# Modulation blocks split into high and low rows on VectorE and summed by one-pass products

## The diff under test

In 17 of the 24 blocks the partial sums are multiplied as one-pass float32r products in place of plain float32 ones. The two columns of `csil` are doubled, so each product also leaves copies in rows 32g+2 and 32g+3. VectorE copies the bank rounded to `ada_r`, and then overwrites `ada_r` with the bank plus `C_LOW` times `ada_r` (`C_LOW` is -1 in the copied rows and 0 elsewhere), which leaves the low parts in the copied rows; `C_BOTH` sums high and low rows. ScalarE's copies in the ConvFFN and attention go to VectorE where they feed such a product. Four opening blocks and the three blocks whose copy stands in `out_act` keep the old way (`whole`). Around this the opening's first two tiles are reordered, with fillers (`warm`), the first head's turn moves from tile 1 to tile 2, two waits move later, and some GpSimd subtractions are split in four.

```diff
@@ values
-        ada_o = sb("ada_o", [P, 512])
+        with ExitStack() as whole:
+            ada_o = sb("ada_o", [P, 512], F32, whole)
+        ada_r = sb("ada_r", [P, 512], F32R)
+        sel_r = sb("sel_r", [P, 2], F32R)
...
@@ TensorE
-            def ada_turn(par, copied):
+            def ada_turn(par, copied, whole=False):
                 pe.wait_ge(ada_copied, copied)
+                rows, to = (ada_o, sel) if whole else (ada_r, sel_r[:])
                 for f in range(4):
                     mm = nc.tensor.matmul(ps[:, 4 + par, 2 * f:2 * f + 2],
-                                          ada_o[:, f * P:(f + 1) * P], sel, start=True, stop=True)
+                                          rows[:, f * P:(f + 1) * P], to, start=True, stop=True)
-            def gate_turn(par, copied):
+            def gate_turn(par, copied, whole=False):
                 pe.wait_ge(ada_copied, copied)
+                rows, to = (ada_o, sel) if whole else (ada_r, sel_r[:])
                 for s in range(2):
-                    mm = nc.tensor.matmul(ps[:, 4 + par + s, :], sel[:, s:s + 1].to_broadcast([P, P]), ada_o[:],
+                    mm = nc.tensor.matmul(ps[:, 4 + par + s, :], to[:, s:s + 1].to_broadcast([P, P]), rows[:],
                                           start=True, stop=True)
+            def warm(n, bank):
+                for _ in range(n):
+                    nc.tensor.transpose(ps[:, bank, 0:P], ident, ident)
...
             ada_first(1, range(4, KT))
-            ada_turn(0, 2)
+            warm(4, 0)
+            ada_turn(0, 2, True)
+            warm(10, 0)
...
             def opening(b):
-                first_pair(b, 0, 0, range(0, 4))
+                first_high(b, 0, range(0, 4))
                 ada_first(2)
-                first_pair(b, 0, 1, range(0, 2))
-                ada_turn(0, 3)
-                first_pair(b, 0, 1, range(2, 4))
+                first_low(b, 0, range(0, 4))
+                ada_turn(0, 3, True)
+                first_high(b, 1, range(0, 4))
                 ada_first(3)
-                ada_turn(0, 4)
+                first_low(b, 1, range(0, 4))
+                ada_turn(0, 4, True)
...
-                    if j == 1:
+                    if j == (2 if first_head else 1):
                         turn(0, adas + 1)
...
-                pe.wait_ge(qk_evac, 4 * h + 4)
+                pe.wait_ge(qk_evac, 4 * h + 3)
...
+                            if proj == 0 and t == 2:
+                                pe.wait_ge(qk_evac, 4 * h + 4)
...
                                     if mode and q == 0 and w == 1:
-                                        (gate_turn if mode == GATE else ada_turn)(0, ada0 + i + 1)
+                                        (gate_turn if mode == GATE else ada_turn)(0, ada0 + i + 1, first)
...
-            pe.wait_ge(av_evac, 3)
             for u in range(KVH, UNITS + 1):
...
+                if u == KVH + 1:
+                    pe.wait_ge(av_evac, 3)
@@ ScalarE
+            nc.scalar.activation(csil[:, :, 2:4], cvec, ACT.Silu)
             nc.scalar.activation(csil[:, :, 0:2], cvec, ACT.Silu).then_inc(csil_ready, 1)
...
-                            if mode == GATE and part > 0:
-                                ada_copy(b, 0, i, 4)
...
-                                    if mode == TURN and q == 0 and w == 0:
-                                        ada_copy(b, 0, i, 4)
...
             for j in range(10):
...
-                if j == 2:
-                    ada_copy(b, 4, 0, 4)
...
-                if u in (0, 2, 3):
-                    av_copy((0, None, 1, 2)[u])
+                if u in (0, 2, 4):
+                    av_copy(u // 2)
@@ GpSimd
-            lo(SEG["ret0"], 0, 0)
+            lo(SEG["ret0"], 0, 0, 4)
...
-                        lo(SEG["att"], j + RING, 0)
+                        lo(SEG["att"], j + RING, 0, 4 if j >= 8 else 1)
@@ VectorE
-                V.tensor_copy(ada_o[:], ps[:, 4 + par, :]).then_inc(ada_copied, 1)
+                if b is None:
+                    V.tensor_copy(ada_o[:], ps[:, 4 + par, :]).then_inc(ada_copied, 1)
+                    return
+                V.tensor_copy(ada_r[:], ps[:, 4 + par, :])
+                dve.drain()
+                V.scalar_tensor_tensor(out=ada_r[:], in0=ada_r[:].bitcast(F32), scalar=cst[:, C_LOW:C_LOW + 1],
+                                       in1=ps[:, 4 + par, :], op0=ALU.mult, op1=ALU.add).then_inc(ada_copied, 1)
...
                                 for w in range(2):
+                                    if q == 0 and w == 1 and (mode == TURN or mode == GATE and part > 0):
+                                        ada_copy(b, 0, i, 0)
...
             for j in range(10):
+                if j == 4:
+                    ada_copy(SEG["att"], 4, 0, 0)
                 if j in (1, 4):
                     gate_add(0, ATT_ADA + 1 + (j == 4), 2, slice(512 * (j == 4), 512 * (j == 4) + 512))
```

More of the change, by code:

```diff
@@ L50 @@
 C_ID, C_SEL, C_ZF, C_ZB = 0, 128, 130, 131
-C_W = 132
+C_BOTH, C_LOW = 132, 134
+C_W = 135
 V_C, V_ADAB, V_NORM, V_DEC, V_SINK = 0, 16, 80, 112, 120
@@ L412, in first_pair @@
                 ts = PART_TOKENS[part]
[L413 to L427, removed]
                 for k in ks:
@@ L440, in first_pair, with first_high, first_low @@
                             mm.then_inc(chunk_done, 1)
+            def first_high(b, part, ks):
+                slots = [weights(b, w, 0) for w in range(2)]
+                pe.wait_ge(hhi_done, half_at(0, PART_TOKENS[part][-1], ks[0] // 4) + 1)
+                for k in ks:
+                    for w, s in enumerate(slots):
+                        for wt in (w_h, w_l):
+                            nc.tensor.matmul(ps[:, 2 * w + part, 0:width(part)], wt[:, s, k * P:(k + 1) * P],
+                                             h_h[:, k, lo_hi(part)], start=(k == 0 and wt is w_h), stop=False)
+            def first_low(b, part, ks):
+                wait_lo(pe, 0, PART_TOKENS[part], ks[0] // 4)
+                for k in ks:
+                    for w in range(2):
+                        s, _ = b.split(w, 0)
+                        mm = nc.tensor.matmul(ps[:, 2 * w + part, 0:width(part)], w_h[:, s, k * P:(k + 1) * P],
+                                              h_l[:, k, lo_hi(part)], start=False, stop=(k == KT - 1))
+                        if k == KT - 1 and part == 1:
+                            mm.then_inc(chunk_done, 1)
+            def warm(n, bank):
+                for _ in range(n):
+                    nc.tensor.transpose(ps[:, bank, 0:P], ident, ident)
             def norm_turn(n, t, hks=(0, 1)):
@@ L613, in _ @@
             norm_turn(0, 0, (0,))
-            ada_turn(0, 1)
+            ada_turn(0, 1, True)
             norm_turn(0, 1, (0,))
@@ L623, in opening @@
             def opening(b):
-                first_pair(b, 0, 0, range(0, 4))
+                first_high(b, 0, range(0, 4))
                 ada_first(2)
-                first_pair(b, 0, 1, range(0, 2))
-                ada_turn(0, 3)
-                first_pair(b, 0, 1, range(2, 4))
+                first_low(b, 0, range(0, 4))
+                ada_turn(0, 3, True)
+                first_high(b, 1, range(0, 4))
                 ada_first(3)
-                ada_turn(0, 4)
+                first_low(b, 1, range(0, 4))
+                ada_turn(0, 4, True)
                 for t in range(TT):
                     norm_turn(0, t, (1,))
-                first_pair(b, 0, 0, range(4, KT))
-                first_pair(b, 0, 1, range(4, KT))
+                for part in range(2):
+                    first_high(b, part, range(4, KT))
+                    first_low(b, part, range(4, KT))
             def head(b, h, first_head):
@@ L891, in _ @@
             first_tiles(b, 2, 6, ATT_ADA)
-            gate_turn(0, ATT_ADA + 1)
+            gate_turn(0, ATT_ADA + 1, True)
             for j in range(2, 10):
@@ L1412, in _, with lo @@
         def _(pool):
-            def lo(b, j, i):
+            def lo(b, j, i, parts=1):
                 s, _ = b.chunk(b.at[j], i)
@@ L1417, in lo @@
                 pool.wait_ge(hi_ready[r], n)
-                nc.gpsimd.tensor_tensor(w_l[:, r, :], raw[:, s, :], w_h[:, r, :].bitcast(F32),
-                                        ALU.subtract).then_inc(raw_used[s], 1)
+                for x in range(parts):
+                    at = slice(x * CH // parts, (x + 1) * CH // parts)
+                    op = nc.gpsimd.tensor_tensor(w_l[:, r, at], raw[:, s, at], w_h[:, r, at].bitcast(F32),
+                                                 ALU.subtract)
+                op.then_inc(raw_used[s], 1)
             nc.gpsimd.memset(small[:, 95:96], EPS).then_inc(eps_set, 1)
@@ L1649, in final @@
                                        op0=ALU.mult, op1=ALU.mult).then_inc(y_ready, 1)
+            dve.wait_ge(const_in, 16)
+            V.tensor_copy(sel_r[:], cst[:, C_BOTH:C_BOTH + 2])
```

(5 more changed lines are left out.)

## The program it belongs to

```python
def adaln(cvec, w, b):                       # w is 1024 x 6144, two vectors
    m = jax.nn.silu(cvec) @ w + b
    return jnp.split(m, N_MOD, axis=-1)

def modulate(x, g, shift, scale):
    return rmsnorm(x, g) * (1.0 + scale) + shift
...
    mc, ml = adaln(c_ctx, ada_w[l], ada_b[l]), adaln(c, ada_w[l], ada_b[l])
    hc, hl = modulate(xc, norm_mix[l], mc[0], mc[1]), modulate(xl, norm_mix[l], ml[0], ml[1])
    ...                                      # mixer: retention or attention
    xc, xl = xc + mc[2] * yc, xl + ml[2] * yl
    hc, hl = modulate(xc, norm_ffn[l], mc[3], mc[4]), modulate(xl, norm_ffn[l], ml[3], ml[4])
    xc = xc + mc[5] * conv_ffn(hc, ffn_w_in[l], ffn_conv_w[l], ffn_conv_b[l], ffn_w_out[l])
    ...                                      # the same for xl with ml[5]
```

## Baseline

| what | before |
|---|---|
| median of 3 runs | 2018.0 us (2017.71 to 2018.42) |
| profiled execution, its own time | 2017.24 us |
| its span | 2015.5 us |
| TensorE busy (PE) | 1968.9 us, 98% |
| VectorE (DVE), ScalarE (ACT), GpSimd (POOL) busy | 1023.5, 658.6, 781.5 us |
| granted TensorE clock, mean | 0.995 of full speed |
| `ada_o` copy on VectorE (L1581), on ScalarE (L1266) | 12 of 0.69 us, 12 of 0.60 us |
| gaps of TensorE before a turn at 22.46, 42.23 and 57.08 us | 0.80, 0.81, 0.84 us |
| TensorE waits at L970 for VectorE's copy (`pT`, L1924) | 8.9 us in 12 waits, the longest 4.0 |
| TensorE idle before `norm_turn` at 27.03 us | 3.52 us, VectorE (L1563) |

### Its profile

One profiled execution on the slowest core, in us unless ns is written; L12 is line 12 of the kernel. 1 busy time (PEld: TensorE's weight loads), 2 busy tenths in 40 slices (PEclk: granted clock), 3 DMA queues, 4 the chain that ended last, 5 costly groups with the idle time before them and its releaser, 6 DMA issues.

```text
span 2015.5 us, 28286 instructions
## 1 busy us (share of the span) xinstructions
PE 1968.9 (98%) x10544; PEld 1654.1 (82%) x10544; DVE 1023.5 (51%) x1434; ACT 658.6 (33%) x1233; POOL 781.5 (39%) x534
## 2 busy tenths in 40 slices
PE   7999999999999999999999999998999999999998
PEld 4787888788788878888888898885578998998996
DVE  3423430442353057662675475765635773674575
ACT  6332223213222225331232234335545231232232
POOL 4343333234333325433223334446865333333332
PEclk9999999999999999999999999999999999999999
DMA  8421332232133213432432221510013322222221
GB/s 341 174 73 63 126 112 91 101 115 73 63 126 115 74 42 116 157 115 74 156 123 96 74 83 63 186 63 6 1 53 126 122 69 81 75 72 84 74 73 53
DMA packets 53557, 195.70 MB, mean 97 GB/s; under 512 B 5969, under 2 KB 7377, under 8 KB 52433
## 3 DMA queue, kind: packets, MB, share of 16 engines
q1 hardware_dynamic: 48096, 174.68, 25.4%
q10 hardware_dynamic: 5360, 19.65, 2.6%
HBM read 187.23 MB, written 7.08 MB: 96 GB/s over the span
## 4 chain that ended last, share of the span: by engine, by line
PE 88%; DVE 3%; issue 3%; POOL 2%; ACT 2%; DVEq 1%; DMA 1%; POOLq 0%; SPq 0%; ACTq 0%
PE ps L544 20%; PE ps L499 19%; PE ps L514 16%; PE ps L492 7%; PE ps L480 5%; PE ps L493 4%; PE ps L730 3%; PE ps L759 2%; PE ps L576 2%; PE ps L494 1%; PE ps L433 1%; DVE front L1563 1%; ACT pr L1352 1%; POOL pr L1536 1%; PE ps L948 1%
## 5 line engine op out<-in xcount | busy, mean ns | idle before, releaser
L1418 POOL TENSOR_TENSOR w_l<-raw,w_h 128x1024 fp32r<-128x1024 f32 x231 | 569.2, 2467 | 1016.6 <-ACT w_h L1053 1016.6
L1053 ACT CAST w_h<-raw 128x1024 fp32r<-128x1024 f32 x232 | 245.2, 1058 | 523.4 <-PE ps L544 270.8
L499 PE MATMUL ps<-hx,w_h 128*128 128x384 f32 x1472 | 375.3, 335 | 0.0
L514 PE MATMUL ps<-w_h,hx 128*128 128x512 f32 x960 | 300.0, 391 | 1.0 <-issue 1.0
L499 PEld LDWEIGHTS ps<-hx,w_h 128*128 128x128 f32 x1472 | 268.2, 188 | 4.1
L499 PE MATMUL ps<-hx,w_l 128*128 128x384 f32 x736 | 247.1, 336 | 0.0
L492 PE MATMUL ps<-hx,w_h 128*128 128x512 f32 x644 | 231.7, 398 | 0.0
L514 PEld LDWEIGHTS ps<-w_h,hx 128*128 128x128 f32 x960 | 180.2, 188 | 42.2 <-issue 4.8
L493 PE MATMUL ps<-hx,w_l 128*128 128x256 f32 x736 | 191.1, 280 | 0.0
L1608 DVE TENSOR_TENSOR ps<-ps,gate 128x512 f32<-128x512 f32 x110 | 76.3, 693 | 219.2 <-PE ps L544 218.9
L514 PE MATMUL ps<-w_l,hx 128*128 128x512 f32 x480 | 186.9, 389 | 0.0
(11 more groups left out here) (230 smaller groups left out, 3199.6 us busy)
## 6 DMA issues: line engine op xcount, KB each, us to landing
raw<-stream_dram SPq DMA_DIRECT2D x312, 512.0 KB, 3.3
first_w<-first_dram SPq DMA_DIRECT2D x16, 512.0 KB, 15.5
gate<-gate_b_dram ACTq DMA_DIRECT2D x4, 1024.0 KB, 4.8
S<-state_dram ACTq DMA_DIRECT2D x4, 1024.0 KB, 8.7
new_state_dram<-st_out ACTq DMA_DIRECT2D x8, 512.0 KB, 5.2
xt<-x_dram ACTq DMA_DIRECT2D x5, 512.0 KB, 9.8
y_dram<-front SPq DMA_DIRECT2D x5, 512.0 KB, 2.6
rope_t<-rope_t_dram ACTq DMA_DIRECT2D x4, 512.0 KB, 3.5
```

Source lines behind the costliest of these rows:

```text
L499: mm = nc.tensor.matmul(ps[:, banks + 1, 0:REST], w, x[:, k, HALF:T], start=(k == 0 and n == 0), stop=(k == KT - 1 and n == 2))
L514: mm = nc.tensor.matmul(ps[:, bank(t), 0:n_cols], x[:, k, t * P:(t + 1) * P], w, start=(k == 0 and n == 0), stop=(k == KT - 1 and n == 2))
L1053: nc.scalar.copy(w_h[:, r, :], raw[:, s, :]).then_inc(hi_ready[r], 1)
L1418: nc.gpsimd.tensor_tensor(w_l[:, r, :], raw[:, s, :], w_h[:, r, :].bitcast(F32), ALU.subtract).then_inc(raw_used[s], 1)
```

## Measured

The edit cost 0.55% of the run time.

The changed kernel takes 2028.6 us (median of 4 runs, 2028.18 to 2031.66) against 2017.86 us before (the three runs of the table and one more): 1.0055 of it, with a 95% interval of 1.0043 to 1.0068. It is slower by 10.7 us, half a per cent.

A forecast was written before the change was run, and what follows sets the result against it. TensorE was taken to bound the kernel, busy for 1968.9 of 2015.5 us. From 2018 us, 12 us of gains and 13 us of costs gave about 2019, called 2018 us, no change that counts; range 2011 to 2025.

The forecast's parts named there:

- 12 us of gains: Whole kernel: cheaper gate blocks 4.8 us, six head turns 2.4, opening and first head about 4, later attention value waits 1.
- 13 us of new waits: ConvFFN turns 3.6 us net, two second gate blocks 2 us, TensorE standing 6 to 8 us at the attention spread.
- two second gate blocks wait 1 us each: 2 us: ConvFFN: TensorE waits 1 us for VectorE's split at each of two second gate blocks, 2 us in all.
- The attention stall: Attention projections: split stands behind tile 3's rotary work on VectorE, so TensorE stands 6 to 8 us at the spread.
- The turns in the ConvFFN loops: ConvFFN loops: each of six turns waits 1 us for VectorE's split for 0.4 us saved, 3.6 us net cost.
- The gain in attention: Attention: the later value waits give 1 us.
- The cheaper products: One-pass spreads take 0.45 us from 1.41, turns 0.4 from 0.81; five gate blocks save 4.8 us, six head turns 2.4.
- the opening: Opening and first head: gaps of 0.81 and 0.84 us close, an evacuation wait moves, fillers help; together about 4 us.
- the fillers: Opening and first head: they keep TensorE's granted clock up, counted within the term of about 4 us.

## Looking back

### Why the prediction was wrong

The forecast was no change, 2018 us, from 12 us of gains and 13 us of new waits, with a range up to 2025 us. The kernel took 2028.6 us.

**The main cause of the slowdown is where VectorE's copy of three gate blocks was put.** TensorE waits 7.8, 7.6 and 8.8 us, 24.2 us in all, for the copy of the second gate block of each ConvFFN and of attention. In attention the copy stands in VectorE's order behind the rotary work on a tile that TensorE has only just finished; in the ConvFFN it stands behind convolutions that VectorE starts late. With these three blocks given back to ScalarE and to the plain product, and all the rest of the change kept, the kernel took 2002.1 us, 16.3 us less than before and 26.5 us less than the changed kernel. With the split and the one-pass products kept but the copy one step earlier in VectorE's order it took 2005.2 us. With the late place kept and the split dropped it took 2031.3 us (one run). So the late place costs 23 of the 26.5 us, and the split in its early place the other 3. The two passes end 1.5 us after they begin, and dropping the second shortened each wait by 0.8 to 1.0 us.

**The step that failed** is the term "two second gate blocks wait 1 us each: 2 us". They waited 7.8 and 8.8 us. The term gave these blocks the wait that was worked out for the turns, from a row of the loop's steady state in which VectorE ended its convolution 0.7 us before TensorE was ready. The second part of a ConvFFN isn't in that state. The second part's modulation block is in the ring of raw chunks until TensorE has used it (795.8 to 797.7 us); ScalarE, in order, stands 7.25 us for the weight chunk behind it (rounded at 800.31 us), evacuates the finished tile only then, and VectorE, idle for 5.4 us, is left with two tiles' convolutions, one after the other, of tiles that TensorE had finished at 795.8 and 804.8 us. TensorE was ready for the spread at 811.9 us, and the split ended at 819.65 us. The last two passes take 2.81 and 2.80 us where they take 0.89 us alone; GpSimd's subtractions run beside them. The Trainium skill, "GPSIMD Engine Reference", Key points, says that GpSimd shares its SBUF interfaces with VectorE and contends with instructions that have two SBUF inputs; the trace agrees, 2.8 against 0.89 us. The trace before showed the late start too: VectorE had its tile from ScalarE only at 810.68 us after 5.56 us of idling, and its gate addition at 825.35 us came 3.4 us after TensorE had gone on from the spread that it reads (821.97 us). What saved the kernel before was that ScalarE's copy (819.49 us, 0.58 us long) did not stand behind VectorE's convolutions.

**The attention stall was right:** 6 to 8 us were forecast, from the rotary chain of tile 3 and the split behind it, and 7.6 us measured.

**The clock was left out of the costs.** Behind each of the three waits TensorE runs at half rate. Granted clock after, by stretches around the waits (span, busy, clock, DMA share, GB/s):

```profile
1298.60:1306.20 7.60, 0.00 (x0) 0.68 0.32 117
1306.20:1311.20 5.00, 5.00 (x15) 0.50 0.00 0
1311.20:1316.20 5.00, 5.00 (x30) 0.96 0.00 0
```

0.50 is the lower of the two levels, 1.2 GHz of 2.4. The spread then takes 1.0 us in place of 0.47, and the tile behind it 8.2, 9.0 and 8.2 us in place of 7.0: 1.8 to 2.5 us for each wait, about 6 us. The Trainium skill, "TensorE: Matmul & The Clock Gate", What's actually happening, gives these two levels for the array's clock, and the rows agree.

**The turns in the ConvFFN loops** were forecast to wait 1 us in each of six: three of them waited, 2.5 us in all. The mechanism was right where it applied, and the count twice what it was.

**The gain in attention was mis-sized too**, 1 us forecast. With the three gate blocks undone, TensorE's stretch from the attention spread to the next modulation block fell from 241.7 us before to 234.8 us. When the two moved value waits (TensorE's wait for the third value copy, and ScalarE's place for that copy) were put back as well, the time rose from 2002.1 to 2007.2 us and the stretch to 240.4 us. The rows before show the knot: ScalarE stood for TensorE's last value tile, VectorE behind ScalarE, and TensorE then behind VectorE. ScalarE, VectorE and TensorE before, in this order:

```profile
1367.66 0.37 ACT L1375 COPY av<-ps 128x256 f32<-128x256 f32 x1 [3.27 <-PE ps L985]
```

```profile
1368.55 0.69 DVE L1931 TENSOR_TENSOR hx<-ps,hx 128x512 fp32r<-128x512 f32 x1 [5.10 <-ACT hx L1384]
```

```profile
1371.65 1.12 PE L970 MATMUL ps<-pT,av 128*64 128x256 f32 x4 [4.04 <-DVE pT L1924]
```

A 4.0 us wait was in the list of waits; only 1 us of it was credited, and nothing for the half-rate stretch that followed it (granted clock 0.53 from 1371.6 to 1375.2 us).

**The cheaper products and the opening held.** A turn fell by 0.44 us against 0.41 forecast. A spread was forecast to fall by 0.96 us, and by its starts it fell by 0.84 us, from 1.31 to 0.47 us; but part of the float32 product's time lies on the next tile. In attention a float32 spread with the tile behind it takes 8.69 us, a one-pass spread without a wait 7.44 us, and a tile without a spread 6.97 us. So a spread costs 1.72 us in float32 and 0.47 us in one pass, and saves 1.25 us. The Trainium skill, "FP8 and Floating Point Precision", TensorE Precision Notes, gives four passes for true float32; the ratio of 3.7 agrees. From the second turn to the last modulation block of the heads the changed kernel is 9.2 us shorter than before (591.1 against 600.3 us), and 8.1 us with the three blocks undone, where gates, turns and opening were to give about 8. What the fillers gave of this is not shown: with the same fillers the granted clock from 26.9 to 31.2 us was 1.00 in the one kernel and 0.63 in the other.

The account: to the forecast's sum of 2019 us the two ConvFFN waits add 14.6 us and the clock about 6 us; the attention gain takes off 6 us, and the turns in the loops 3.6 us, since their 2.5 us of waits are met by six cheaper turns. The heads take off one more. That gives some 2029 us, against 2028.6 us. The total is as close as 10 us to the forecast only because gains that were counted too low and turns that were charged too much made up for half of the missed 20 us.

### What to carry to other kernels

Before moving a copy to another engine, read what stands ahead of it in that engine's order at that very place, not at the steady state of the loop next to it: a copy behind work on the tile that TensorE has just finished is a wait of that whole chain, and a copy behind work that another engine has held up takes over that delay. A wait also has its half-rate stretch to be counted, when it is made and when it is taken away: here each wait of TensorE of 4.0 to 8.8 us in mid-kernel had one. The split, placed a step early, cost 3 us where with its late place it cost 26.5.

### What the runs showed of the hardware

- TensorE's clock fell within each wait of 7.6 to 8.8 us (0.63 to 0.80 over the wait) and stayed low behind it; it fell as well around a wait of 4.0 us in attention (0.80 over the 34.5 us that hold it). With the copies one step earlier it was 0.59 over the 4.0 us behind a wait of 2.5 us, and 0.54 over the 3.5 us behind one of 2.1 us.

- In the opening fillers of 14 small transposes took up part of the gaps of TensorE; its wait at 27 us is 1.5 us in place of 3.5. This did not settle the clock. The first line is the kernel before, the second the changed kernel, and the third the kernel with the three gate blocks undone, which has the same fillers and the same wait:

```profile
27.00:31.30 4.30, 4.27 (x24) 0.62 1.03 409
```

```profile
26.90:31.20 4.30, 4.12 (x36) 1.00 1.02 409
```

```profile
26.90:31.20 4.30, 4.30 (x24) 0.63 1.03 412
```

- A convolution pass of VectorE with two SBUF inputs on 641 columns took 0.89 us alone. In the changed kernel 30 of 176 such passes took 2.76 to 3.12 us, all beside a subtraction of GpSimd; seven others that by their rows also lay for the most part beside one took 0.89 us. The copy of 512 columns from PSUM took 0.68 to 0.69 us in all 17 cases, two of them beside such a subtraction.
